# Moving the transposes of V between its two halves, and respacing the pooling products, in the attention stage of a two-block network

## The chip, the cores and the metric

The kernel runs on one core of a Trainium2 chip. The metric is the device time of one execution in microseconds, the median of several runs.

## The reference

The network is an attention block with a pooling branch, an LRU block, two SwiGLU blocks and an mLSTM/S5 block, on one sequence of 1024 tokens and 1024 channels. The change touches only the first mixer:

```python
def forgetting_attention(q, k, v, log_f):        # 8 heads of 64, blocks of 128 queries
    c = jnp.cumsum(log_f, axis=1).transpose(0, 2, 1)
    s = einsum('bhqd,bshd->bhqs', qb, k) * Dh**-0.5 + cb[..., None] - c[:, :, None, :]
    p = jax.nn.softmax(jnp.where(mask, s, -jnp.inf), axis=-1)
    return einsum('bhqs,bshd->bqhd', p, v)

def multiscale_pool(u, pool_w, pool_scale):      # 4 groups of 128 channels, windows 2, 4, 8, 16
    ...                                          # trailing mean over the window minus the token
    mixed = einsum('bsgd,gde->bsge', pooled, pool_w)
    return mixed.reshape(B, S, POOL_WIDTH) * pool_scale

def even_mixer(h, w_in, b_f, pool_w, pool_scale, w_out):
    q, k, v, f_logit, u = split(h @ w_in)
    return concatenate([forgetting_attention(q, k, v, log_f), multiscale_pool(u, ...)]) @ w_out
```

## The kernel before

Every fp32 product is three TensorE passes over operands split in a high and a low part; GpSimd splits the weights (L345, L347). The attention stage goes through four pairs of heads, 16 steps each (two heads of eight query blocks, a block of query i having (i+1)*128 keys). In a step TensorE computes the scores, VectorE adds the decay and takes the extreme (L1346), ScalarE takes the exponential (L1256), VectorE normalises, TensorE transposes the probabilities (L1153), ScalarE and VectorE split them (L1267, L1356), and every second step TensorE multiplies them with V. Between these, TensorE takes items of filler from a generator, a number for each step (`pace`), half of them rounded up right behind the scores ("early") and the rest at the end of the step: in pairs 0 to 2 the projections q, k and v of the next pair and the transposes of V, in pair 3 the projections u of the pooling branch and its four mixing products. All filler results go through one bank, `ps[:, 7, :]`, so each half result must have been copied out by ScalarE, and for q, k and the transposes subtracted by VectorE too, before the next one may start. ScalarE and VectorE take these copies in program order, in `filled(g, early)`, behind the work of that step. GpSimd makes the trailing means of the pooling branch (`pooled`), and ScalarE makes the high part of each (L1242), on which `pooled` waits before its last instruction (L1029) and everything behind it.

Of the kernel before, what the change touches and what calls it, by code (L numbers as in the profile page):

```python
# [14 lines left out]
KT = D // P  # L15
# [189 lines left out]
def block_program(nc, A, out_x):  # L205
# [75 lines left out]
    def sem(name):  # L281
        if name not in sems:
            sems[name] = nc.alloc_semaphore(name)
        return sems[name]
# [654 lines left out]
    def fox(tmp_free):  # L939
# [22 lines left out]
        half_done, qkv_hi, low_done, vt_ready, vt_done = (  # L962
            sem(f"fox_{n}") for n in ("half_done", "qkv_hi", "qkv_low", "vt_ready", "vt_transposed"))
# [13 lines left out]
        def done(name):  # L977
            return multiplied, stream.number(N, chunk[name])


        pair_work = ([f"{n}{h}" for n in "qk" for h in range(2) for _ in range(KT)]
                     + [f"v{h}" for h in range(2) for _ in range(KT)] + ["turn0", "turn1"])
        pool_work = ([f"u{i}{h}" for i in range(3) for h in range(2) for _ in range(KT)] + ["mix00", "mix01"]
                     + [f"u3{h}" for h in range(2) for _ in range(KT)] + [f"mix{i}{h}" for i in range(1, 4) for h in range(2)])
        pace = ((4, 4, 4, 4, 3, 3, 2, 1, 4, 3, 4, 4, 4, 3, 2, 1),) * 3 + ((7, 7, 7, 6, 6, 6, 5, 4, 8, 6, 4, 2, 0, 2, 0, 2),)
        ends = [{} for _ in range(FOX_PAIRS)]
        for j in range(FOX_PAIRS):
            work, at = (pair_work if j < 3 else pool_work), 0
# [52 lines left out]
        def mixed_in(i):  # L1041
            return sum1 if POOL_WINDOWS[groups[i]] in (2, 8) else sum0

        def pe(e):

            def half_chunk(name, h):
                j = chunk[name]
                s = stream.slot(N, j)
                e.wait_ge(split, stream.number(N, j))
                for k in range(KT):  # L1050
                    w = slice(k * P, (k + 1) * P)
                    ins = product(e, ps[:, 7, :], w_hi[s][:, w], w_lo[s][:, w], H_hi[:, k, halves[h]], H_lo[:, k, halves[h]], k == 0, k == KT - 1)
                    if k == KT - 1:
                        ins.then_inc(multiplied if h else half_done, 1)
                    yield

            def next_pair(p):
                for h in range(2):
                    e.wait_ge(low_done, 6 * p - 3 + h)
                    yield from half_chunk(f"q{p}", h)  # L1060
                for h in range(2):
                    e.wait_ge(low_done, 6 * p - 3 + 2 + h)
                    yield from half_chunk(f"k{p}", h)
                for h in range(2):
                    if h:
                        e.wait_ge(vt_ready, 2 * p)
                    else:
                        e.wait_ge(low_done, 6 * p - 3 + 4)
                    yield from half_chunk(f"v{p}", h)
                for h in range(2):  # L1070
                    if h:
                        e.wait_ge(low_done, 6 * p - 3 + 5)
                    else:
                        e.wait_ge(vt_ready, 2 * p + 1)
                    for k in range(4 * h, 4 * h + 4):
                        ins = e.transpose(ps[:, 7, (k % 4) * P:(k % 4 + 1) * P], v_t[:, k * P:(k + 1) * P], ident[:, :])
                    ins.then_inc(vt_done, 1)
                    yield
# [37 lines left out]
            for g in range(STEPS + 2):  # L1116
                j, n = g // (2 * KT), g % (2 * KT)
                if g < STEPS:
                    if n == 0:
                        filler = next_pair(j + 1) if j < 3 else pools()  # L1120
                        e.wait_ge(low_done, 6 * j + 1 if j else 2)
                    if g >= 2:
                        e.wait_ge(maxed, g - 1)
                    hd, i, bank, x = n // KT, n % KT, 2 * (g % 2), j % 2
                    r, qs = slice(64 * hd, 64 * hd + 64), slice(i * P, (i + 1) * P)
                    for h in range(2):
                        width = min(HALF, length(g) - h * HALF)
                        if width <= 0:
                            continue
                        ends_here, ks = h == (length(g) - 1) // HALF, slice(h * HALF, h * HALF + width)  # L1130
                        ins = product(e, ps[:, bank + h, 0:width], q_hi[x][r, qs], q_lo[x][r, qs], k_hi[x][r, ks], k_lo[x][r, ks], True, not ends_here)
                        if ends_here:
                            ins = e.matmul(ps[:, bank + h, width - P:width], ident_b[:, :], causal_b[:, :], start=False, stop=True)
                    ins.then_inc(scored, 1)
                    for _ in range((pace[j][n] + 1) // 2):
                        next(filler)
# [56 lines left out]
        def act(e):  # L1193
# [17 lines left out]
            def cat(k):  # L1211
                e.activation(H_hi[:, k, :], Y[:, k, :], ACT.Copy).then_inc(cat_hi, 1)

            def filled(g, early):
                j, n = g // (2 * KT), g % (2 * KT)
                if j < 3:
                    p = j + 1
                    x = p % 2
                    for h in range(2):
                        if ends[j][f"q{h}"] == (g, early):  # L1220
                            e.wait_ge(*(done(f"q{p}") if h else (half_done, 3 * p - 2)))
                            e.activation(q_hi[x][:, halves[h]], ps[:, 7, :], ACT.Copy, scale=0.125).then_inc(qkv_hi, 1)
                        if ends[j][f"k{h}"] == (g, early):
                            e.wait_ge(*(done(f"k{p}") if h else (half_done, 3 * p - 1)))
                            e.activation(k_hi[x][:, halves[h]], ps[:, 7, :], ACT.Copy).then_inc(qkv_hi, 1)
                        if ends[j][f"v{h}"] == (g, early):
                            e.wait_ge(*(done(f"v{p}") if h else (half_done, 3 * p)))
                            e.activation(v_t[:, halves[h]], ps[:, 7, :], ACT.Copy).then_inc(vt_ready, 1)
                        if ends[j][f"turn{h}"] == (g, early):
                            e.wait_ge(vt_done, 2 * p + h)  # L1230
                            e.activation(v_hi[x][:, 4 * h:4 * h + 4, :].rearrange("p k n -> p (k n)"), ps[:, 7, :], ACT.Copy).then_inc(qkv_hi, 1)
                else:
                    for i in range(4):
                        for h in range(2):
                            if ends[j][f"u{i}{h}"] == (g, early):
                                e.wait_ge(*(done(f"u{i}") if h else (half_done, 10 + i)))
                                e.activation(Y[:, 4 + groups[i], halves[h]], ps[:, 7, :], ACT.Copy).then_inc(u_ready, 1)
                        if (i == 0 and n == 4 and not early) or (i and not early and ends[j][f"mix{i - 1}1"][0] == g):
                            e.wait_ge(pool_ready, 2 * i + 1)
                            if i:  # L1240
                                e.wait_ge(pool_mixed, 2 * i)
                            e.activation(mix_hi[:, :], mixed_in(i)[:, PAD:], ACT.Copy).then_inc(pool_hi_done, 1)  # L1242
                    if n in (11, 12, 13) and not early:
                        e.wait_ge(*done("u3"))
                        cat(n - 11)

            for g in range(STEPS + 3):
                j, n = g // (2 * KT), g % (2 * KT)
# [13 lines left out]
                if 1 <= g <= STEPS:  # L1262
                    i = (g - 1) % KT
# [1715 lines left out]
    pl = prelude()  # L2979
    b0 = boundary("b0", None, "mix_pre0", seam=("fox", 0))  # L2980
    fx = fox(b0["tmp_free"] + [(gains_stored, 16)])
    b1 = boundary("b1", "mix_post0", "ffn_pre0", fx["out"], fx["free"], seam=("ffn0_first", 0))
    f0 = ffn(0, b1["tmp_free"], fx["free"])
# [103 lines left out]
```

## Time and profile before

| | |
|---|---|
| median of 3 runs | 3493.78 us (3493.35 to 3496.76) |
| the profiled execution | 3496.76 us, span 3495.0 us |
| TensorE matmul busy | 3372.0 us (96%) |
| VectorE, ScalarE, GpSimd busy | 1715.5, 761.7, 1473.9 us (49%, 22%, 42%) |
| chain that ended last | TensorE 78%, VectorE 10%, GpSimd 4% |
| attention stage, pairs 0 to 2 (88 to 328 us) | TensorE busy 228.75 of 240 us |
| attention stage, pair 3 (328 to 445 us) | TensorE busy 101.61 of 117 us |
| ScalarE copy of one filler half out of PSUM (L1228), median | 588 ns |

The busy share of TensorE is an average over all stages; the windows say how much idle time of TensorE lies in the stretch that the change touches. In a row of the timeline the first number is the start and the second the duration, in us; a bracket at its end gives the idle time of the engine ahead of it and what ended it.

### The profile page before, as it was taken

The numbers are of one execution on the slowest core, as the hardware profiler recorded it, in microseconds if no ns is written. First come the engines' busy times: TensorE is split into PE (matmuls) and PEld (weight loads), VectorE is DVE, ScalarE is ACT, GpSimd is POOL, SyncE is SP. The second block draws the span as 40 slices with busy tenths as digits, with TensorE's granted clock in tenths as the row PEclk, the third lists the DMA queues.
The fourth block names the chain that finished last, engine by engine and source line by source line (L and its number), as shares of the span: only waits on it lengthen the run. The fifth ranks groups of instructions, "written<-read, shape, count | busy, mean of one in ns | idle before, by whom it ended". The sixth has DMA issues, their size and how long they took to land.

```text
span 3495.0 us, 39308 instructions
## 1 busy us (share of the span) xinstructions
PE 3372.0 (96%) x15603; PEld 2748.3 (79%) x15603; DVE 1715.5 (49%) x1828; ACT 761.7 (22%) x1110; POOL 1473.9 (42%) x723
## 2 busy tenths in 40 slices
PE   7999899999999999998999999999899999999998
PEld 5777677888888888887888888887787777877787
DVE  5444415333233357776423323347767566664641
ACT  4333323000000033334100000023112223232211
POOL 4111765333333355455333333356563322313165
PEclk9999999999999999999999999999999999999999
DMA  5110042111111141123111111133223210211133
GB/s 171 31 31 28 19 139 79 43 48 48 48 48 48 48 144 43 42 67 127 49 48 48 48 48 48 48 108 106 64 78 116 70 39 30 57 30 51 36 120 115
DMA packets 242206, 227.92 MB, mean 65 GB/s; under 512 B 8829, under 2 KB 204069, under 8 KB 242105
## 3 DMA queue, kind: packets, MB, share of 16 engines
q1 hardware_dynamic: 221504, 183.46, 17.3%
q10 hardware_dynamic: 20600, 43.07, 3.6%
q8 instruction: 68, 1.11, 0.1%
q14 instruction: 34, 0.27, 0.0%
HBM read 188.65 MB, written 33.64 MB: 64 GB/s over the span
## 4 chain that ended last, share of the span: by engine, by line
PE 78%; DVE 10%; POOL 4%; issue 3%; ACT 3%; ACTq 1%; DMA 0%; DVEq 0%; SPq 0%; POOLq 0%
PE ps L357 25%; PE ps L359 24%; PE ps L358 24%; PE ps L642 1%; POOL Y L760 1%; PE ps L2566 1%; POOL w_lo L347 1%; POOL w_hi L345 1%; PE ps L1153 1%; ACTq L2170 1%; DVE Y L806 1%; DVE ml_st_lo L2807 1%; ACT b_junk L507 0%; DVE ml_st L2803 0%; PE ps L2033 0%
## 5 line engine op out<-in xcount | busy, mean ns | idle before, releaser
L345 POOL TENSOR_TENSOR w_hi<-raw,one_col 128x1024 fp32r<-128x1024 f32 x275 | 543.0, 1975 | 1780.1 <-PE ps L359 1763.9
L357 PE MATMUL ps<-H_hi,w_hi 128*128 128x512 f32 x2720 | 1084.4, 399 | 40.9 <-POOL w_lo L347 9.6
L359 PE MATMUL ps<-H_hi,w_lo 128*128 128x512 f32 x2720 | 1064.4, 391 | 0.0
L358 PE MATMUL ps<-H_lo,w_hi 128*128 128x512 f32 x2720 | 1063.0, 391 | 0.0
L347 POOL TENSOR_TENSOR w_lo<-raw,w_hi 128x1024 fp32r<-128x1024 f32 x275 | 690.7, 2511 | 21.5
L357 PEld LDWEIGHTS ps<-H_hi,w_hi 128*128 128x128 f32 x2720 | 514.2, 189 | 154.5 <-issue 22.3
L359 PEld LDWEIGHTS ps<-H_hi,w_lo 128*128 128x128 f32 x2720 | 513.0, 189 | 108.9
L358 PEld LDWEIGHTS ps<-H_lo,w_hi 128*128 128x128 f32 x2720 | 514.0, 189 | 102.3 <-issue 1.9
L359 PE MATMUL ps<-w_hi,ffn_f_lo 128*128 128x512 f32 x704 | 273.9, 389 | 0.0
L357 PE MATMUL ps<-w_hi,ffn_f_hi 128*128 128x512 f32 x704 | 273.9, 389 | 0.0
L358 PE MATMUL ps<-w_lo,ffn_f_hi 128*128 128x512 f32 x704 | 273.9, 389 | 0.0
L1462 DVE TENSOR_TENSOR Y<-Y,ps 128x1024 f32<-128x1024 f32 x160 | 193.3, 1217 | 157.2 <-PE ps L359 157.2
L1451 DVE SCALAR_TENSOR_TENSOR ffn_f<-ffn_a,ps 128x1024 f32<-128x1024 f32 x44 | 53.7, 1221 | 344.9 <-PE ps L359 344.8
L1448 DVE SCALAR_TENSOR_TENSOR ffn_a<-ffn_th,ps 128x1024 f32<-128x1024 f32 x44 | 53.7, 1221 | 337.5 <-ACT ffn_th L1440 337.0
L1440 ACT ACTIVATE ffn_th<-ps 128x1024 f32<-128x1024 f32 x44 | 45.2, 1027 | 739.9 <-PE ps L359 739.8
L1453 DVE TENSOR_TENSOR ffn_f_lo<-ffn_f,ffn_f_hi 128x1024 fp32r<-128x1024 f32 x44 | 136.4, 3099 | 49.6 <-ACT ffn_f_hi L1442 49.6
L359 PEld LDWEIGHTS ps<-w_hi,ffn_f_lo 128*128 128x128 f32 x704 | 132.1, 188 | 27.5
L357 PEld LDWEIGHTS ps<-w_hi,ffn_f_hi 128*128 128x128 f32 x704 | 132.1, 188 | 27.4
L358 PEld LDWEIGHTS ps<-w_lo,ffn_f_hi 128*128 128x128 f32 x704 | 132.1, 188 | 27.4
L1442 ACT ACTIVATE ffn_f_hi<-ffn_f 128x1024 fp32r<-128x1024 f32 x44 | 46.7, 1062 | 461.9 <-DVE ffn_f L1451 461.9
L760 POOL TENSOR_TENSOR Y<-Y,b_X 128x1024 f32<-128x1024 f32 x32 | 76.4, 2392 | 42.5 <-DVE Y L806 34.4
L819 DVE SCALAR_TENSOR_TENSOR H_lo<-ps,par,H_hi 128x512 fp32r<-128x512 f32 x80 | 59.9, 749 | 57.1 <-ACT H_hi L538 55.8
(479 smaller groups left out, 4678.0 us busy)
## 6 DMA issues: line engine op xcount, KB each, us to landing
raw<-in_w_in SPq DMA_DIRECT2D x49, 512.0 KB
raw<-in_ffn_w_gate SPq DMA_DIRECT2D x44, 512.0 KB
raw<-in_ffn_w_up SPq DMA_DIRECT2D x44, 512.0 KB
raw<-in_ffn_w_down SPq DMA_DIRECT2D x44, 512.0 KB
x_dram<-Y SPq DMA_DIRECT2D x32, 512.0 KB, 5.3
b_X<-x_dram SPq DMA_DIRECT2D x24, 512.0 KB, 5.5
raw<-in_ev_w_in SPq DMA_DIRECT2D x17, 512.0 KB
raw<-in_od_w_in SPq DMA_DIRECT2D x16, 512.0 KB
```

What stands on the lines that cost most here:

```text
L345: pool.tensor_tensor(w_hi[s][:, :n], raw[s][:, :n], one_col[:, :].broadcast_to([P, n]), ALU.mult).then_inc(split_hi, 1)
L347: pool.tensor_tensor(w_lo[s][:, :n], raw[s][:, :n], f32(w_hi[s][:, :n]), ALU.subtract).then_inc(split, 1)
L357: pe.matmul(o, l_hi, r_hi, start=first, stop=False)
L358: pe.matmul(o, l_hi, r_lo, start=False, stop=False)
L359: return pe.matmul(o, l_lo, r_hi, start=False, stop=last)
L760: e.tensor_tensor(Y[:, i, :], Y[:, i, :], x_tile(i), ALU.add).then_inc(q["x_made"], 1)
L819: e.scalar_tensor_tensor(H_lo[:, k, halves[h]], ps[:, 6 + k % 2, :], col(pre, k), f32(H_hi[:, k, halves[h]]), ALU.mult, ALU.subtract).then ...
L1442: e.activation(f_hi[par_][:, t, :], f[t][:, :], ACT.Copy).then_inc(f_hi_done, 1)
L1448: e.scalar_tensor_tensor(a[t][:, :], th[t][:, :], 1.0, pair(2 * t), ALU.add, ALU.mult).then_inc(f_dve, 1)
L1451: e.scalar_tensor_tensor(f[t][:, :], a[t][:, :], 0.5, pair(2 * t + 1), ALU.mult, ALU.mult).then_inc(f_dve, 1)
L1453: e.tensor_tensor(f_lo[par_][:, t, :], f[t][:, :], f32(f_hi[par_][:, t, :]), ALU.subtract).then_inc(f_dve, 1)
L1462: e.tensor_tensor(rows, rows, ps[:, 2 * (n % 4):2 * (n % 4) + 2, :], ALU.add).then_inc(y_added, 1)
```

## The change

In pairs 0 to 2 the four transposes of the first half of V (`turn0`) come between the two half projections `v0` and `v1`, at the start of step 12, where they followed both, at the end of step 14. The waits move with them: `v1` now starts only when VectorE has subtracted the result of `turn0`, and `turn0` when ScalarE has copied `v0`. The pace of these pairs stays, so `v1` ends one item later, at the end of step 14. In pair 3 the six mixing products after `u3` go to steps 11, 12, 13, 14, 15, 15, where they went to steps 11, 11, 13, 13, 15, 15; the high parts that follow them on ScalarE (`i` = 2 and 3) move from steps 11 and 13 to 12 and 14. The high part of the first pooled group (`i` = 0) moves on ScalarE from the end of step 4 to the end of step 6.

```diff
--- before.py
+++ after.py
@@ -979,10 +979,10 @@
 
 
         pair_work = ([f"{n}{h}" for n in "qk" for h in range(2) for _ in range(KT)]
-                     + [f"v{h}" for h in range(2) for _ in range(KT)] + ["turn0", "turn1"])
+                     + [f"v{h}" if k < KT else f"turn{h}" for h in range(2) for k in range(KT + 1)])
         pool_work = ([f"u{i}{h}" for i in range(3) for h in range(2) for _ in range(KT)] + ["mix00", "mix01"]
                      + [f"u3{h}" for h in range(2) for _ in range(KT)] + [f"mix{i}{h}" for i in range(1, 4) for h in range(2)])
-        pace = ((4, 4, 4, 4, 3, 3, 2, 1, 4, 3, 4, 4, 4, 3, 2, 1),) * 3 + ((7, 7, 7, 6, 6, 6, 5, 4, 8, 6, 4, 2, 0, 2, 0, 2),)
+        pace = ((4, 4, 4, 4, 3, 3, 2, 1, 4, 3, 4, 4, 4, 3, 2, 1),) * 3 + ((7, 7, 7, 6, 6, 6, 5, 4, 8, 6, 4, 1, 1, 1, 1, 2),)
         ends = [{} for _ in range(FOX_PAIRS)]
         for j in range(FOX_PAIRS):
             work, at = (pair_work if j < 3 else pool_work), 0
@@ -1062,16 +1062,9 @@
                     e.wait_ge(low_done, 6 * p - 3 + 2 + h)
                     yield from half_chunk(f"k{p}", h)
                 for h in range(2):
-                    if h:
-                        e.wait_ge(vt_ready, 2 * p)
-                    else:
-                        e.wait_ge(low_done, 6 * p - 3 + 4)
+                    e.wait_ge(low_done, 6 * p - 3 + 4 + h)
                     yield from half_chunk(f"v{p}", h)
-                for h in range(2):
-                    if h:
-                        e.wait_ge(low_done, 6 * p - 3 + 5)
-                    else:
-                        e.wait_ge(vt_ready, 2 * p + 1)
+                    e.wait_ge(vt_ready, 2 * p + h)
                     for k in range(4 * h, 4 * h + 4):
                         ins = e.transpose(ps[:, 7, (k % 4) * P:(k % 4 + 1) * P], v_t[:, k * P:(k + 1) * P], ident[:, :])
                     ins.then_inc(vt_done, 1)
@@ -1235,7 +1228,7 @@
                             if ends[j][f"u{i}{h}"] == (g, early):
                                 e.wait_ge(*(done(f"u{i}") if h else (half_done, 10 + i)))
                                 e.activation(Y[:, 4 + groups[i], halves[h]], ps[:, 7, :], ACT.Copy).then_inc(u_ready, 1)
-                        if (i == 0 and n == 4 and not early) or (i and not early and ends[j][f"mix{i - 1}1"][0] == g):
+                        if (i == 0 and n == 6 and not early) or (i and not early and ends[j][f"mix{i - 1}1"][0] == g):
                             e.wait_ge(pool_ready, 2 * i + 1)
                             if i:
                                 e.wait_ge(pool_mixed, 2 * i)
```

## Rows read from the trace of the kernel before

**Rows 1.** Timeline, pair 1, steps 12 to 14, around the transposes of V.

```profile
224.00 0.82 DVE L1346 CUSTOM_DVE_ANT_0 s<-ps,negc_b 128x640 f32<-128x640 f32 x1 [1.65 <-issue]
224.87 0.83 ACT L1256 ACTIVATE p<-s,fox_stat 128x640 f32<-128x640 f32 x1 [1.61 <-DVE fox_stat L1346]
...
237.13 0.66 PE L1076 MATMUL ps<-ident,v_t 128*128 128x128 f32 x4 [1.44 <-ACT v_t L1228]
...
238.84 0.69 DVE L1320 TENSOR_TENSOR vA_lo<-ps,vA_hi 128x512 fp32r<-128x512 f32 x1
```

**Rows 2.** Timeline, pair 3, steps 4 to 9, ScalarE, GpSimd and TensorE.

```profile
363.42 2.41 POOL L1029 TENSOR_TENSOR pool_lo<-pool_sum,pool_hi 128x1024 fp32r<-128x1024 f32 x1 [1.45 <-ACT pool_hi L1242]
...
379.85 0.36 ACT L1274 ACTIVATE Y<-ps 64x256 f32<-64x256 f32 x1
...
384.71 0.22 POOL L1027 TENSOR_TENSOR pool_sum<-pool_sum,Y 128x16 f32<-128x16 f32 x1
...
402.02 0.50 PE L357 MATMUL ps<-H_hi,w_hi 128*128 128x512 f32 x1 [0.69 <-ACT Y L1237]
```

## The prediction

> TensorE sets the pace of the attention stage: 228.75 of 240 us busy in pairs 0 to 2. No product is added, so the time moves by the waits alone.
>
> Pairs 0 to 2. Removed is the wait of the late transposes for the copy of V, 1.44 us in pair 1 [rows 1], and about the same in the other two. Added is a wait inside step 12: behind the transposes the second half of V needs the bank, and its release is queued behind VectorE's 0.82 us and ScalarE's exponential, which starts at 224.87 and takes 0.83 us and a short accumulator read [rows 1]. Then come a copy of 0.6 us and a subtraction of 0.69 us [rows 1], so the bank is free at about 227.2, while TensorE has finished scores and transposes at about 224.6: 2.6 to 2.8 us idle. Net +1.3 us a pair, +4 us for three.
>
> Pair 3. The first high part slides from about 362.3 to about 380.2, behind the copy at 379.85. From the start of GpSimd's low part to the end of the next pooled group there are 384.93 - 363.42 = 21.5 us [rows 2], so that group ends at about 402.9 and its high part at 404; the exponential and the copy behind it on ScalarE come to about 405.2, and the product that started at 402.02 [rows 2] starts some 3 us later. The GpSimd chain stays 5 to 6 us late for the third and fourth groups, on which the last mixing products wait: +6 us at the end of the stage. Idle stretches may also lower the granted clock, some 1 us.
>
> The sum is +11 us: 3504.5 us.
>
> It would end on the other side if the slack of GpSimd (it stood idle 13.8 us ahead of the second low part) absorbed the shift, and the respaced products and earlier exponential of step 14 shortened the tail: 3491 us.
>
> I expect 3504.5 us, between 3498 and 3511, with chances of 0.06 for faster, 0.16 for within 0.2% and 0.78 for slower.

## The result, and the profile after

| | before | after |
|---|---|---|
| median of 5 runs | 3493.78 us (3491.59 to 3496.76) | 3510.76 us (3509.52 to 3512.68) |
| ratio | | 1.0053, 95% interval 1.0042 to 1.0063 |
| span of the profiled execution | 3495.0 us | 3509.9 us |
| TensorE matmul busy | 3372.0 us | 3374.0 us |
| scores of step 1 of pair 3 end, in the trace | 335.1 us | 341.1 us |
| GpSimd starts on the weights behind the stage (first split after it waited 13 us for TensorE) | 456.82 us | 475.16 us |

The change costs 17.0 us by the medians. The busy time of TensorE is the same within 2 us, so this is waiting, and slower matmuls show in it only a little. All of it arises in the attention stage. The profiled execution of before was the slowest of its five (3496.76 us; that of after took 3511.6 us), so the spans differ by 14.9 us only. It loses this time where nothing was changed: its pair 0 starts 1.4 us behind that of after and is 4 us behind by step 1, and after the stage it falls back again, from 18.3 us ahead in the last row to 14.9 us at the end. From the start of pair 0 to the last row, the kernel after takes 19.8 us longer in these two traces.

The windows of after, with those of before in the table ahead (TensorE 228.75 of 240 us in the first three, 101.61 of 117 us in the fourth; columns: busy us and instructions of PE, PEld, DVE, ACT, POOL, then granted clock, DMA share, GB/s):

```profile
88.00:166.00 78.00, 71.86 (x378) 55.38 (x378) 38.93 (x92) 27.93 (x56) 13.11 (x6) 0.96 0.12 33
166.00:248.00 82.00, 76.10 (x416) 59.22 (x417) 39.24 (x97) 29.57 (x62) 13.11 (x6) 0.98 0.08 22
248.00:328.00 80.00, 74.89 (x406) 58.05 (x406) 37.76 (x97) 28.51 (x62) 8.86 (x5) 0.98 0.11 30
328.00:445.00 117.00, 100.12 (x501) 78.00 (x499) 47.53 (x104) 37.31 (x71) 66.33 (x41) 0.94 0.07 23
445.00:463.00 18.00, 8.33 (x42) 7.37 (x43) 10.21 (x14) 6.25 (x10) 11.37 (x5) 0.69 0.10 32
```

TensorE is busy for 222.85 us in the first three windows, 5.9 us less than before, and the stage now reaches 18 us further, into a window where TensorE is busy for less than half of the time.

Timeline of after, step 12 of pair 1, and further down the late transposes (answering to [rows 1]). In this and the following timelines only the rows that the argument needs are shown; `...` marks the longer gaps:

```profile
225.54 0.61 PE L1069 MATMUL ps<-ident,v_t 128*128 128x128 f32 x4
225.75 0.82 DVE L1339 CUSTOM_DVE_ANT_0 s<-ps,negc_b 128x640 f32<-128x640 f32 x1 [1.66 <-issue]
226.61 0.83 ACT L1249 ACTIVATE p<-s,fox_stat 128x640 f32<-128x640 f32 x1 [1.61 <-DVE fox_stat L1339]
227.44 0.57 ACT L1224 ACTIVATE vA_hi<-ps 128x512 fp32r<-128x512 f32 x1
228.04 0.69 DVE L1313 TENSOR_TENSOR vA_lo<-ps,vA_hi 128x512 fp32r<-128x512 f32 x1 [1.47 <-ACT vA_hi L1224]
228.79 0.50 PE L357 MATMUL ps<-H_hi,w_hi 128*128 128x512 f32 x1 [2.64 <-DVE vA_lo L1313]
...
230.46 0.63 PE L358 MATMUL ps<-H_lo,w_hi 128*128 128x512 f32 x1
230.88 0.63 PE L359 MATMUL ps<-H_hi,w_lo 128*128 128x512 f32 x1
...
234.65 0.40 PE L358 MATMUL ps<-H_lo,w_hi 128*128 128x512 f32 x1
234.89 0.39 PE L359 MATMUL ps<-H_hi,w_lo 128*128 128x512 f32 x1
...
244.28 0.65 PE L1069 MATMUL ps<-ident,v_t 128*128 128x128 f32 x4 [0.24 <-ACT v_t L1221]
245.74 0.39 PE L357 MATMUL ps<-pt_hi,vB_hi 128*128 128x256 f32 x1 [0.81 <-DVE pt_lo L1349]
```

The chain is the one that the prediction drew: extreme, exponential, copy, subtraction, and 2.64 us of idle TensorE. Behind it the products start 0.42 us apart (230.46, 230.88) where they start 0.24 us apart at 234.65. The granted clock says the same: 1.00 during the wait, 0.50 behind it, and so in all three pairs. The late wait of 1.44 us in the kernel before had such a stretch behind it too, in pairs 1 and 2, which the last two rows show. After, then before:

```profile
226.00:229.00 3.00, 0.36 (x3) 0.21 (x2) 1.50 (x5) 1.40 (x3) 0.00 (x0) 1.00 0.00 0
...
230.00:233.00 3.00, 3.00 (x9) 1.96 (x8) 0.69 (x1) 0.97 (x2) 0.00 (x0) 0.50 0.00 0
...
238.00:241.00 3.00, 3.00 (x13) 2.16 (x13) 2.39 (x4) 0.78 (x2) 1.79 (x1) 0.62 0.03 3
321.00:327.00 6.00, 6.00 (x27) 5.25 (x26) 3.23 (x8) 1.83 (x4) 1.09 (x1) 0.50 0.50 162
```

In pair 3 (answering to [rows 2]), and then the third and the fourth pooled group:

```profile
388.03 2.41 POOL L1029 TENSOR_TENSOR pool_lo<-pool_sum,pool_hi 128x1024 fp32r<-128x1024 f32 x1 [20.03 <-ACT pool_hi L1235]
397.79 0.50 PE L357 MATMUL ps<-pool_hi,w_hi 128*128 128x512 f32 x1 [1.84 <-POOL w_lo L347]
411.54 0.80 PE L357 MATMUL ps<-H_hi,w_hi 128*128 128x512 f32 x1 [2.70 <-ACT Y L1230]
...
432.20 2.70 POOL L1029 TENSOR_TENSOR pool_lo<-pool_sum,pool_hi 128x1024 fp32r<-128x1024 f32 x1 [5.08 <-ACT pool_hi L1235]
435.00 0.77 PE L357 MATMUL ps<-pool_hi,w_hi 128*128 128x512 f32 x1 [4.09 <-issue]
...
447.82 2.87 POOL L1029 TENSOR_TENSOR pool_lo<-pool_sum,pool_hi 128x1024 fp32r<-128x1024 f32 x1 [4.07 <-ACT pool_hi L1235]
450.79 0.77 PE L357 MATMUL ps<-pool_hi,w_hi 128*128 128x512 f32 x1 [6.74 <-POOL pool_lo L1029]
```

The same places in the kernel before, third and fourth group:

```profile
416.77 2.41 POOL L1029 TENSOR_TENSOR pool_lo<-pool_sum,pool_hi 128x1024 fp32r<-128x1024 f32 x1 [1.34 <-ACT pool_hi L1242]
419.28 0.47 PE L357 MATMUL ps<-pool_hi,w_hi 128*128 128x512 f32 x1 [0.55 <-issue]
...
429.23 1.06 ACT L1242 ACTIVATE pool_hi<-pool_sum 128x1024 fp32r<-128x1024 f32 x1 [4.05 <-POOL pool_sum L1027]
430.37 2.35 POOL L1029 TENSOR_TENSOR pool_lo<-pool_sum,pool_hi 128x1024 fp32r<-128x1024 f32 x1 [1.17 <-ACT pool_hi L1242]
432.82 0.76 PE L357 MATMUL ps<-pool_hi,w_hi 128*128 128x512 f32 x1 [1.79 <-issue]
```

The first low part starts 24.6 us later than before (6 us of that are brought from the pairs). TensorE waits 1.84 us for the weights of the first mixing product, which it did not before, and 2.70 us in step 9 instead of 0.69 us. For the third and fourth group GpSimd waits 5.08 and 4.07 us for ScalarE, where it waited 1.34 and 1.17 us, and TensorE 4.09 and 6.74 us, where it waited 0.55 and 1.79 us. In all six traces the last mixing product starts 0.10 us behind the end of the fourth low part: the chain of GpSimd sets the end of the stage.

### The profile page after: what moved, and what is told of

Read it like the earlier page. It is cut to its first block, busy times and chain, and to the rows that moved or that the text cites. A ratio compares the mean times of both kernels' runs of the same rounds, so it can differ in the third digit from the quotient of the medians.

```text
span 3509.9 us, 39308 instructions
## 1 busy us (share of the span) xinstructions
PE 3374.0 (96%) x15603; PEld 2751.5 (78%) x15603; DVE 1716.2 (49%) x1828; ACT 761.5 (22%) x1110; POOL 1470.3 (42%) x723
## 4 chain that ended last, share of the span: by engine, by line
PE 78%; DVE 10%; issue 4%; POOL 3%; ACT 3%; ACTq 1%; DMA 1%; DVEq 0%; SPq 0%; POOLq 0%
PE ps L357 25%; PE ps L359 24%; PE ps L358 24%; PE ps L642 1%; PE ps L2559 1%; POOL w_lo L347 1%; PE ps L1146 1%; ACTq L2163 1%; DVE Y L806 1%; POOL w_hi L345 1%; DVE ml_st_lo L2800 1%; POOL Y L760 0%; ACT b_junk L507 0%; DVE ml_st L2796 0%; PE ps L2026 0%
```

## The experiments

All four ran on one chip beside 31 runs of the kernel before, with a median of 3492.85 us.

**Only the transposes moved, pair 3 as before.**

```diff
-                     + [f"v{h}" for h in range(2) for _ in range(KT)] + ["turn0", "turn1"])
+                     + [f"v{h}" if k < KT else f"turn{h}" for h in range(2) for k in range(KT + 1)])
...
-                    if h:
-                        e.wait_ge(vt_ready, 2 * p)
-                    else:
-                        e.wait_ge(low_done, 6 * p - 3 + 4)
+                    e.wait_ge(low_done, 6 * p - 3 + 4 + h)
                     yield from half_chunk(f"v{p}", h)
-                for h in range(2):
-                    if h:
-                        e.wait_ge(low_done, 6 * p - 3 + 5)
-                    else:
-                        e.wait_ge(vt_ready, 2 * p + 1)
+                    e.wait_ge(vt_ready, 2 * p + h)
```

> Only the move of the first transposes of V (and their waits) in pairs 0 to 2; pair 3 as before. Theory: in each pair TensorE stands idle 2.6 us in step 12 until VectorE has subtracted the transposed half, and then runs about 3 us at the lower of the two granted clocks, 1.5 us more; the late wait of 1.44 us goes. Between +2.4 and +3 us a pair, 3501 to 3503 us. Rival: the wait is given back behind it, because the late steps then wait for less, and the whole cost lies in pair 3: 3493 to 3496 us.

Measured: 3502.84 us, +10.0 us, ratio 1.0026 (1.0017 to 1.0036). The rival falls. The time is at the upper edge of the 3501 to 3503 us that the theory gave, and the cost of a pair, 3.3 us, is above its 2.4 to 3 us. In its trace, step 14 of pair 0, and below it two rows of the kernel before:

```profile
156.54 1.90 POOL L345 TENSOR_TENSOR w_hi<-raw,one_col 128x1024 fp32r<-128x1024 f32 x1 [23.09 <-PE ps L359]
...
156.82 2.09 DVE L1344 TENSOR_SCALAR p<-p,fox_stat 128x896 f32<-128x896 f32 x1
...
158.84 0.94 DVE L1349 TENSOR_TENSOR pt_lo<-ps,pt_hi 128x768 fp32r<-128x768 f32 x1
...
159.84 0.38 PE L357 MATMUL ps<-pt_hi,vA_hi 128*128 128x256 f32 x1 [0.81 <-DVE pt_lo L1349]
...
154.11 1.89 POOL L345 TENSOR_TENSOR w_hi<-raw,one_col 128x1024 fp32r<-128x1024 f32 x1 [17.62 <-PE ps L359]
155.76 0.73 DVE L1351 TENSOR_SCALAR p<-p,fox_stat 128x896 f32<-128x896 f32 x1
```

The second half of V ends one item later, so GpSimd's split of the next weights starts later too, at 156.54, 0.28 us ahead of VectorE's normalisation of step 14. That takes 2.09 us; in step 14 of the kernel before the same form, started 1.65 us into the split, took 0.73 us. The low part behind it is late, and TensorE waits 0.81 us for it.

**Only the first high part, from step 4 to step 6.**

```diff
-                        if (i == 0 and n == 4 and not early) or ...
+                        if (i == 0 and n == 6 and not early) or ...
```

> Only the high part of the first pooled group goes from the end of step 4 to the end of step 6; everything else as before. Theory: GpSimd waits about 18 us longer for it, uses up its 13.8 us of slack ahead of the second low part, and is then 5 to 6 us late: TensorE waits for the weights of the mixing products (about 1.8 us), the exponential of step 9 stands behind the late second high part, and mixing products 2 and 3 are late by as much. +5 to +7 us, 3499 to 3501 us. Rival: the slack of GpSimd takes the shift up, and only the respaced products cost: 3493 to 3495 us.

Measured: 3497.61 us, +4.8 us, ratio 1.0014 (1.0005 to 1.0023). The time lies between the two ranges, 1.4 us under that of the theory and 2.6 us above that of the rival. Its timeline, GpSimd, ScalarE and TensorE in pair 3:

```profile
378.66 2.43 POOL L1029 TENSOR_TENSOR pool_lo<-pool_sum,pool_hi 128x1024 fp32r<-128x1024 f32 x1 [20.37 <-ACT pool_hi L1242]
388.25 0.50 PE L357 MATMUL ps<-pool_hi,w_hi 128*128 128x512 f32 x1 [2.03 <-POOL w_lo L347]
...
399.94 1.06 ACT L1242 ACTIVATE pool_hi<-pool_sum 128x1024 fp32r<-128x1024 f32 x1 [1.79 <-POOL pool_sum L1027]
401.08 2.38 POOL L1029 TENSOR_TENSOR pool_lo<-pool_sum,pool_hi 128x1024 fp32r<-128x1024 f32 x1 [1.17 <-ACT pool_hi L1242]
402.72 0.50 PE L357 MATMUL ps<-H_hi,w_hi 128*128 128x512 f32 x1 [0.69 <-ACT Y L1237]
...
435.00 0.77 PE L357 MATMUL ps<-pool_hi,w_hi 128*128 128x512 f32 x1 [3.81 <-issue]
```

GpSimd's slack is gone: before, it waited 13.8 us for the second high part; now ScalarE waits 1.79 us for GpSimd there. Counted from the start of pair 3, the second low part (401.08) starts after 74.6 us, and after 70.3 us in the trace with the spacing alone (next experiment), whose code is the same up to there: 4.3 us later. From the second to the fourth low part it is 31.5 us, as before (31.6 us). Two waits say nothing by themselves. ScalarE's 4.07 us at the fourth group stood in the kernel before as 4.05 us. The last mixing product's 3.81 us are 1.79 us in the trace of the kernel before, but 3.79 us in that with the transposes alone, whose pair 3 is the same as before. And the product of step 9, which the theory of the whole change had waiting longer, waits 0.69 us as before; TensorE loses its time ahead of it, with 2.03 us for the weights of the first mixing product and seven microseconds at the lower clock behind (390 to 397 us), where before there were three.

**Only the spacing of the mixing products.**

```diff
- ((7, 7, 7, 6, 6, 6, 5, 4, 8, 6, 4, 2, 0, 2, 0, 2),)
+ ((7, 7, 7, 6, 6, 6, 5, 4, 8, 6, 4, 1, 1, 1, 1, 2),)
```

> Only the spacing of the mixing products (steps 11, 12, 13, 14, 15, 15) and with it the place of the third and fourth high parts on ScalarE, at the ends of steps 12 and 14; the first high part stays at step 4. Theory: the third high part comes 3 us later, behind the exponential and the split of step 12, the pooled group behind it starts as much later, and the last two mixing products wait for it: +3 to +5 us, 3497 to 3499 us. Rival: ScalarE no longer holds back the exponential of step 14, and this makes up for it: 3490 to 3494 us.

Measured: 3497.63 us, +4.8 us, ratio 1.0012 (1.0003 to 1.0021), within the range of the theory. The rival falls. Its timeline around the third and fourth group:

```profile
412.76 0.29 POOL L1027 TENSOR_TENSOR pool_sum<-pool_sum,Y 128x16 f32<-128x16 f32 x1
...
414.60 0.83 ACT L1256 ACTIVATE p<-s,fox_stat 128x640 f32<-128x640 f32 x1 [0.78 <-DVE fox_stat L1346]
...
416.43 1.06 ACT L1242 ACTIVATE pool_hi<-pool_sum 128x1024 fp32r<-128x1024 f32 x1
420.36 0.76 PE L357 MATMUL ps<-pool_hi,w_hi 128*128 128x512 f32 x1 [4.07 <-issue]
...
428.92 0.23 POOL L1027 TENSOR_TENSOR pool_sum<-pool_sum,Y 128x16 f32<-128x16 f32 x1
...
432.07 1.06 ACT L1242 ACTIVATE pool_hi<-pool_sum 128x1024 fp32r<-128x1024 f32 x1
436.17 0.77 PE L357 MATMUL ps<-pool_hi,w_hi 128*128 128x512 f32 x1 [6.32 <-POOL pool_lo L1029]
```

GpSimd has the third mean ready at 413.05, and ScalarE takes its high part at 416.43, behind the exponential and the split of step 12: 3.4 us lost. With the fourth it is 429.15 and 432.07: 2.9 us. TensorE stands idle 4.07 and 6.32 us ahead of the products behind them. From the second to the fourth low part GpSimd now takes 36.8 us instead of 31.6 us.

**The transposes moved, but the second half of V kept out of step 12.** As the first experiment, and in pairs 0 to 2:

```diff
- ((4, 4, 4, 4, 3, 3, 2, 1, 4, 3, 4, 4, 4, 3, 2, 1),) * 3
+ ((4, 4, 4, 4, 3, 3, 2, 1, 4, 3, 4, 4, 1, 5, 3, 1),) * 3
```

> The move of the transposes in pairs 0 to 2 as in the change, pair 3 as before, but the pace of steps 12 to 15 is 1, 5, 3, 1 instead of 4, 3, 2, 1, so that step 12 holds the transposes alone and the second half of V starts in step 13. Theory: the cost is that this half waits for the bank in the same step; without it there is no idle time of 2.6 us and no stretch at the lower clock behind it, and what stays is what fewer products do in the short step 12, which is under 1 us a pair: 3492 to 3496 us. Rival: the cost lies in the order itself (the copies of ScalarE and VectorE put ahead of their own work in step 12), and stays: 3500 to 3503 us.

Measured: 3487.88 us, ratio 0.9982 (0.9972 to 0.9991) to the kernel before: 5.0 us faster than it, and 15.0 us faster than with the transposes moved alone. The rival falls. The theory held in kind, and its size missed on the good side. Timeline of pair 1:

```profile
221.77 0.61 PE L1069 MATMUL ps<-ident,v_t 128*128 128x128 f32 x4
...
222.22 0.60 PE L1146 MATMUL ps<-ident,p 128*128 128x128 f32 x4
222.75 0.50 PE L357 MATMUL ps<-k_hiB,q_hiB 64*128 64x512 f32 x1
...
224.28 0.69 DVE L1313 TENSOR_TENSOR vA_lo<-ps,vA_hi 128x512 fp32r<-128x512 f32 x1 [1.47 <-ACT vA_hi L1224]
...
225.03 0.50 PE L357 MATMUL ps<-H_hi,w_hi 128*128 128x512 f32 x1 [0.80 <-DVE vA_lo L1313]
```

The transposes of the probabilities and the scores of step 13 now fill the time in which the bank is emptied; 0.80 us stay idle, and the granted clock of 222 to 232 us is 1.00. The pace moves more than this wait, though: the late transposes have no wait left at all (1.44 us in the kernel before, 0.24 us with the transposes moved alone), no stretch at the lower clock stands behind them, and the wait of 0.81 us behind them is gone, since the normalisation of step 14 now starts ahead of GpSimd's split.

**The stretches side by side.** In us, from the starts of VectorE's extreme (L1346, or L1339) and of GpSimd's low parts (L1029), in the six traces:

| | as in the kernel before | changed |
|---|---|---|
| step 12 to the end of the pair, pairs 0 to 2 | 21.1 in three pairs, 22.4 in five, 23.9 in one (three traces) | 25.3 to 25.4 in all six with the transposes moved; 20.4 in all three with the second half of V a step later |
| start of pair 3 to the second low part | 68.6 to 70.3 | 74.2 and 74.6 with the high part moved |
| second to fourth low part | 31.5 to 31.7 | 36.8 and 37.2 with the new spacing |

The 21.1 us are the pairs in which the late wait of 1.44 us had no stretch at the lower clock behind it, the 22.4 us those in which it had one of some 3 us, the 23.9 us the one with 7 us.

## Why the prediction was right in direction and too small

**Main cause.** The change costs 17.0 us (3493.78 to 3510.76 us, ratio 1.0053, 1.0042 to 1.0063; 3504.5 us were forecast, 3511 us as the most, and the median of all 19 recorded executions is 3511.88 us) because it gives TensorE work whose operand or bank is released by instructions that stand behind other work in ScalarE's and VectorE's program order. The greater part lies in pairs 0 to 2: with only the transposes of V moved the kernel took 3502.84 us against 3492.85 us, +10.0 us. There the second half of V needs the bank that its forerunner's transposes have just filled, in the same step, and TensorE stands idle 2.64 us and then runs some 3 us at a granted clock of 0.50. With the same order, and the second half of V started one step later, the kernel took 3487.88 us, 15.0 us less, so the order itself does not cost: the cost goes with the place of the next items. Of the 5.0 us that this gives a pair, 1.8 us are the shorter wait (0.80 us) and 1.5 us the clock behind it; 1.05 us more are two later waits that the same shift of items took away (0.81 and 0.24 us), and the rest is not traced. The rest is pair 3, where the high part of the first pooled group moved alone cost 4.8 us (3497.61 us), and the new spacing of the mixing products alone 4.8 us (3497.63 us). The three ratios, 1.0026, 1.0014 and 1.0012, add up to 1.0052.

**The wait in step 12: right, with its length.** The prediction had the second half of V waiting 2.6 to 2.8 us behind extreme, exponential, copy and subtraction; the trace of after shows 2.64 us, and 2.64 or 2.65 us in each of the three pairs.

**The net of a pair: too small, +1.3 us predicted, +3.3 us measured (10.0 us over three pairs).** Step 12 grew by 4.14 us: in pair 1 the scores of steps 12 and 13 end 4.68 us apart before and 8.82 us after. 2.64 us of that are idle, and the other 1.5 us come because behind the idle stretch the granted clock is 0.50 for some three microseconds (1.2 instead of 2.4 GHz): products start 0.42 us apart instead of 0.24 us. The prediction had allowed about 1 us for the clock in the whole kernel; it was 1.5 us in each of three places. This is the term that was mis-sized, and it was left out on the other side too: the late wait that the change takes away had a stretch at 0.50 behind it in two of three pairs, worth 1.3 us or more each (from step 12 to its end a pair took 21.1 us without one and 22.4 us with one of some 3 us, against 25.35 us after). So the change costs 4.2 us in a pair where the kernel before had no such stretch and 2.9 us where it had one. The Trainium skill, TensorE: Matmul & The Clock Gate, section "What's actually happening", describes a clock gate with just these two states; the traces here agree, with 1.00 and 0.50 in the windows at either side of 230 us in pair 1 of the kernel after.

**The late wait of 1.44 us: gone, but partly replaced.** The prediction took all of it off; the transposes of the second half still wait 0.24 us. Behind them a new wait of 0.81 us came, in every pair, which the prediction did not have: the split of the next weights on GpSimd now starts just ahead of VectorE's normalisation, which took 2.09 us instead of 0.73 us.

**The first high part: right on GpSimd, wrong on where TensorE waits.** The prediction let GpSimd's 13.8 us of slack be used up and its chain run 5 to 6 us late, for +6 us. Moved alone, the high part cost 4.8 us, and the second low part came 4.3 us later. But the prediction had the product of step 9 start 3 us late behind the exponential. With the high part moved alone this product waited 0.69 us, as before; TensorE had lost the time ahead of it, waiting 2.03 us for the weights of the first mixing product, which GpSimd split late, and then running at the lower clock. With the whole change it waited 1.84 us for those weights and 2.70 us at step 9.

**The spacing of the mixing products: not priced, and it cost 4.8 us.** The prediction put it at nothing in its sum and named it only as a possible gain of the other side. But the spacing also moves the third and fourth high parts on ScalarE behind the exponential and split of one more step. GpSimd had these means ready 3.4 and 2.9 us before ScalarE took them (with the spacing changed alone), and since GpSimd starts the next group only behind its own low part, both delays add up on the chain to the last mixing product: from the second to the fourth low part it took 36.8 us instead of 31.6 us. In the kernel before, the third stood ready 0.2 us before ScalarE took it, and for the fourth ScalarE had been waiting 4.05 us, so nothing was lost there.

**The sum.** 4 + 6 + 1 = 11 us were predicted. Measured alone, the pairs cost 10.0 us where 4 us and the 1 us for the clock stood, the high part 4.8 us where 6 us stood, and the spacing 4.8 us where nothing stood. These are 19.6 us; the whole change cost 17.0 us by its five runs and 19.0 us by the 19 executions against the 31 of the kernel before, and the interval of its ratio reaches from 14.7 to 22 us. That the total forecast fell short by only 6 us is in part luck, as the high part was priced too high while the other two were too low. The strongest case for the other side, that GpSimd's slack would take the shift up, was refuted by the high part moved alone: the kernel was 4.8 us slower, and at the second group ScalarE waited 1.79 us for GpSimd, where GpSimd had waited 13.8 us for ScalarE.

## What to carry to other kernels

When an item of filler is moved between two others that share its bank, ask not whether its input is ready but when the bank is given back, and put work that needs neither in between: the same order cost 10.0 us with the next item in the same step, and gained 5.0 us with it in the next step. Price an idle stretch of TensorE with what the lower clock takes behind it, on both sides of the change: here 1.5 us behind each wait of 2.64 us, and 1.3 us behind most waits of 1.44 us. A move that looks like slack on one engine has to be followed on the engine that waits in program order for it: slack of 13.8 us was not enough for a shift of 19 us. A chain with no slack pays for every later place in the queue.

## What was unexpected in the hardware

VectorE's TENSOR_SCALAR from SBUF to SBUF took 2.09 us for 128x896 fp32 where it started 0.28 us behind a GpSimd TENSOR_TENSOR of 1.90 us, in all six pairs with the transposes moved; it ended 0.47 us behind the GpSimd instruction. With no GpSimd instruction beside it, it took 0.69 us, and 0.73 us where it started 0.24 us before the end of the GpSimd instruction. In the kernel with the second half of V one step later, VectorE came first by 0.40 us: it took 0.69 us and the GpSimd instruction 2.04 us.

```profile
152.99 0.69 DVE L1344 TENSOR_SCALAR p<-p,fox_stat 128x896 f32<-128x896 f32 x1
153.39 2.04 POOL L345 TENSOR_TENSOR w_hi<-raw,one_col 128x1024 fp32r<-128x1024 f32 x1 [19.64 <-PE ps L359]
```

The Trainium skill, SBUF — State Buffer, section "Who interferes with whom", says that a VectorE instruction in its two-port mode and GpSimd contend for one pair of ports, and that the one that comes second is fully blocked. The trace agrees with that where VectorE came 0.28 us behind; where VectorE came first, GpSimd's instruction grew by 0.14 us over an overlap of 0.29 us, and the 0.24 us at the end of a GpSimd instruction cost VectorE 0.04 us, so there the traces show less than a full block (the spans of GpSimd are rough). That the overlap is the cause was not tried by itself.
